# Small projection over four column strips, normalisations on ScalarE, a seventh place for first-layer expert weights

### Which function is being tuned?

```python
def trunk_layer(x, mod, p, init_state):
    shift1, scale1, gate1, shift2, scale2, gate2 = (mod[:, i, None, :] for i in range(6))
    h = layer_norm(x) * (1.0 + scale1) + shift1
    mixed, final_state = token_mixer(h, p, init_state)     # proj = h @ w_in, three mixers, merge, w_out
    x = layer_norm(DN_ALPHA * x + gate1 * mixed, p['ln1_g'], p['ln1_b'])
    h = layer_norm(x) * (1.0 + scale2) + shift2
    x = layer_norm(DN_ALPHA * x + gate2 * hier_moe(h, p), p['ln2_g'], p['ln2_b'])
    return x, final_state
# hier_moe: 4 groups of 8 experts, one group per token, its top 2 experts
# hid = silu(h @ w_e1) * (h @ w_e3);  y = (hid * gate) @ w_e2
```

### What was edited?

Four of the five token tiles are normalised by ScalarE, each one tile behind VectorE's statistics. The last modulation load comes as two halves with a semaphore each. The small projection's eight products over the contraction go to four column strips of 32 outputs, and the matmul that turned the result now also sums the strips. First-layer expert weights have a seventh place, in the memory of the residual `x1`; `x1` is stored to DRAM in the `out` stage and loaded again behind the last weights.

```diff
@@ first normalisation, SyncE
-            for m in MODS:
+            for m in MODS[:3]:
                 sp.dma_start(mod_at[m], A["mods"][m]).then_inc(got_mod[m], 16)
+            for f in range(2):
+                sp.dma_start(mod_at[3][:, 2048 * f:2048 * f + 2048], A["mods"][3][:, 2048 * f:2048 * f + 2048]).then_inc(
+                    got_last if f else got_mod[3], 16)
@@ ScalarE
             for t in range(NT):
                 act.wait_ge(vs.sem, vs.after("mv", t))
                 act.activation(rstd[:, t:t + 1], mv[:, t, 1:2], ACT.Sqrt, bias=col(E_LN)).then_inc(as_.step("sqrt", t), 1)
+                if t:
+                    act.wait_ge(vs.sem, vs.after("shift", t - 1))
+                    act.activation(x_sb[:, t - 1, :], x_sb[:, t - 1, :], ACT.Identity, scale=rstd[:, t - 1:t],
+                                   bias=shift[:, t - 1:t]).then_inc(as_.step("xn", t - 1), 1)
@@ VectorE, inside the loop over the token tiles, after bn_aggr
-            for t in range(NT):
-                dve.wait_ge(as_.sem, as_.after("sqrt", t))
-                dve.reciprocal(rstd[:, t:t + 1], rstd[:, t:t + 1]).then_inc(vs.step("rec", t), 1)
-                dve.wait_ge(vs.sem, vs.after("rec", t))
-                dve.tensor_scalar(x_sb[:, t, :], x_sb[:, t, :], mv[:, t, 0:1], rstd[:, t:t + 1], ALU.subtract,
-                                  ALU.mult).then_inc(vs.step("xn", t), 1)
+                if t:
+                    dve.wait_ge(as_.sem, as_.after("sqrt", t - 1))
+                    dve.reciprocal(rstd[:, t - 1:t], rstd[:, t - 1:t]).then_inc(vs.step("rec", t - 1), 1)
+                    dve.wait_ge(vs.sem, vs.after("rec", t - 1))
+                    dve.scalar_tensor_tensor(shift[:, t - 1:t], mv[:, t - 1, 0:1], -1.0, rstd[:, t - 1:t], ALU.mult,
+                                             ALU.mult).then_inc(vs.step("shift", t - 1), 1)
+            t = NT - 1
...
+            dve.tensor_scalar(x_sb[:, t, :], x_sb[:, t, :], mv[:, t, 0:1], rstd[:, t:t + 1], ALU.subtract,
+                              ALU.mult).then_inc(vs.step("xn", t), 1)
@@ TensorE, modulation product m
+                if m == 3:
+                    mod_rows(pe, 0, bank[5 + m // 2], mod_at[m], 4)
+                    pe.wait_ge(got_last, 16)
+                    mod_rows(pe, 4, bank[5 + m // 2], mod_at[m][:, 2048:4096], 4).then_inc(ps.step("mod", m), 1)
...
             pe.wait_ge(vs.sem, vs.after("xn", NT - 1))
+            pe.wait_ge(as_.sem, as_.after("xn", NT - 2))
@@ small projection, TensorE
-            for k in range(KD):
-                pe.matmul(bank[6][0:32, :], w_small[:, k, :], hT[:, k, P:T], start=(k == 0), stop=(k == KD - 1))
-                mm = pe.matmul(bank[7][0:32, 0:P], w_small[:, k, :], hT[:, k, 0:P], start=(k == 0), stop=(k == KD - 1))
+            for out, cs in ((bank[6][:, :], slice(P, T)), (bank[7][:, 0:P], slice(0, P))):
+                for k in range(KD):
+                    lo = 32 * (k % 4)
+                    mm = pe.matmul(out[lo:lo + 32, :], w_small[:, k, :], hT[:, k, cs], start=(k < 4), stop=(k >= 4))
...
+                        pe.wait_ge(v1.sem, v1.after("fold", 2))
                         for t in range(NT):
-                            mm = pe.transpose(bank[6][:, 32 * t:32 * t + 32], tr[0:32, tok(t)], ident[0:32, 0:32])
+                            mm = pe.matmul(bank[6][:, 32 * t:32 * t + 32], tr[:, tok(t)], spn[:, 0:32], start=True, stop=True)
@@ copies of it on ScalarE and VectorE; the matrix that folds the strips, VectorE
-            act.activation(tr[0:32, P:T], bank[6][0:32, :], ACT.Copy).then_inc(a1.step("st", 0), 1)
+            act.activation(tr[:, P:T], bank[6][:, :], ACT.Copy).then_inc(a1.step("st", 0), 1)
...
+            for i in range(2):
+                dve.tensor_tensor(spn[:, 32 * i:32 * i + 32], ident[:, 64 * i:64 * i + 32], ident[:, 64 * i + 32:64 * i + 64],
+                                  ALU.add).then_inc(v1.step("fold", i), 1)
+            dve.wait_ge(v1.sem, v1.after("fold", 1))
+            dve.tensor_tensor(spn[:, 0:32], spn[:, 0:32], spn[:, 32:64], ALU.add).then_inc(v1.step("fold", 2), 1)
@@ places for first-layer expert weights
-        (mT1_off + 24576, mT1_off + 32768), (rows_off + 8192, rows_off + 16384), (rows_off + 24576, rows_off + 32768)))]
+        (mT1_off + 24576, mT1_off + 32768), (rows_off + 8192, rows_off + 16384), (rows_off + 24576, rows_off + 32768),
+        (yA_off, yA_off + 8192)))]
...
+    slot1 = lambda x: x % 7 if x < NE else (x - NE + 4) % 6
+    in_slot = lambda x: [y for y in range(x + 1) if slot1(y) == slot1(x)]
@@ out stage, SyncE, for each token tile t
                 sp.dma_start(h2d[t * P:t * P + P, :], h2[:, t % 3, :]).then_inc(sent8[t % 3], 16)
+                sp.dma_start(x1d[t * P:t * P + P, :], x1[:, t, :]).then_inc(x1_sent, 16)
@@ expert units, SyncE
         def first_half(expert, x, i):
-            sp.wait_ge(pt_m.sem[("f1a", "f1")[i]], user_of(x - 6) + 1)
-            load_half(sp, EXPERT(expert), x % 6, i)
+            if x == 6:
+                sp.wait_ge(x1_sent, 16 * NT)
+            else:
+                sp.wait_ge(pt_m.sem[("f1a", "f1")[i]], user_of(in_slot(x)[-2]) + 1)
+            load_half(sp, EXPERT(expert), x, i)
...
-        for i in range(2):
-            for x in (NSTAT, NSTAT + 1):
-                first_half(expert_of(x), x, i)
+        assert NSTAT == 6
+        for x in (NSTAT, NSTAT + 1):
+            first_halves(expert_of(x), x)
...
         rest(NP)
+
+        sp.wait_ge(pt_m.sem["f1"], user_of([x for x in range(NE) if slot1(x) == 6][-1]) + 1)
+        for t in range(NT):
+            sp.dma_start(x1[:, t, :], x1d[t * P:t * P + P, :]).then_inc(got_x1[t], 16)
@@ final stage, VectorE
             def residual(t):
+                dve.wait_ge(got_x1[t], 16)
                 dve.wait_ge(p11.sem, p11.after("sum", t))
```

More of the change, by code:

```diff
@@ L192, in program @@
     rstd = sb("rstd", [P, NT])
+    shift = sb("shift", [P, NT])
     w_small_off = base0 + 12 * CW * 4 + 4 * CW * 4 + (2 * RAW * 4 + 31) // 32 * 32 + 2 * ((2 * CW * 4 + 31) // 32 * 32)
@@ L203, in program @@
     got_mod = [nc.alloc_semaphore(f"got_mod{i}") for i in range(4)]
+    got_last = nc.alloc_semaphore("got_last_mod_half")
     got_ws = nc.alloc_semaphore("got_w_small")
     vs = Steps(nc, "ln1_vector", [("zero", 0), ("cond", 0)]
-               + [(k, t) for t in range(NT) for k in (("p0", "p1") if t else ()) + ("stat0", "stat1", "mv")]
-               + [(k, t) for t in range(NT) for k in ("rec", "xn")]
+               + [x for t in range(NT) for x in [(k, t) for k in (("p0", "p1") if t else ()) + ("stat0", "stat1", "mv")]
+                  + ([("rec", t - 1), ("shift", t - 1)] if t else [])]
+               + [("rec", NT - 1), ("xn", NT - 1)]
                + [x for q in range(2) for x in [("modc", q), ("modc", 2 + q), ("scale", q)] + [("h", 4 * q + j) for j in range(3)]])
-    as_ = Steps(nc, "ln1_scalar", [("tanh", 0)] + [("sqrt", t) for t in range(NT)]
+    as_ = Steps(nc, "ln1_scalar", [("tanh", 0)] + [x for t in range(NT) for x in [("sqrt", t)] + ([("xn", t - 1)] if t else [])]
                 + [x for q in range(2) for x in [("row", q), ("row", 2 + q)] + [("hc", 4 * q + j) for j in range(4)] + [("h", 4 * q + 3)]])
@@ L274, in _ @@
                 dve.bn_aggr(mv[:, t, :], stats[:, t, :, :]).then_inc(vs.step("mv", t), 1)
-            for t in range(NT):
-                dve.wait_ge(as_.sem, as_.after("sqrt", t))
-                dve.reciprocal(rstd[:, t:t + 1], rstd[:, t:t + 1]).then_inc(vs.step("rec", t), 1)
-                dve.wait_ge(vs.sem, vs.after("rec", t))
-                dve.tensor_scalar(x_sb[:, t, :], x_sb[:, t, :], mv[:, t, 0:1], rstd[:, t:t + 1], ALU.subtract,
-                                  ALU.mult).then_inc(vs.step("xn", t), 1)
+                if t:
[5 more added lines that the diff above has]
+            t = NT - 1
+            dve.wait_ge(as_.sem, as_.after("sqrt", t))
+            dve.reciprocal(rstd[:, t:t + 1], rstd[:, t:t + 1]).then_inc(vs.step("rec", t), 1)
+            dve.wait_ge(vs.sem, vs.after("rec", t))
+            dve.tensor_scalar(x_sb[:, t, :], x_sb[:, t, :], mv[:, t, 0:1], rstd[:, t:t + 1], ALU.subtract,
+                              ALU.mult).then_inc(vs.step("xn", t), 1)
             for q in range(2):
@@ L300, in mod @@
                     pe.wait_ge(as_.sem, as_.after("row", m - 1))
-                mod_rows(pe, 0, bank[5 + m // 2], mod_at[m], KD).then_inc(ps.step("mod", m), 1)
+                if m == 3:
[3 more added lines that the diff above has]
+                else:
+                    mod_rows(pe, 0, bank[5 + m // 2], mod_at[m], KD).then_inc(ps.step("mod", m), 1)
             def columns(m):
@@ L382, in dve_scan @@
         return out + ([("sum", 0)] if d and b == 3 else [])
-    lab_v = [("pad", 0), ("prep", 0), ("prep", 1), ("prep", 2), ("st", 0), ("sm", 0), ("sm", 1), ("sm", 2), ("sm", 3), ("sm", 4), ("sm", 5)]
```

(36 more changed lines are left out.)

### What does the profiler show before the change?

One profiled execution on the slowest core, in us unless ns is written; L12 is line 12 of the kernel. 1 busy time (PEld: TensorE's weight loads), 2 busy tenths in 40 slices (PEclk: granted clock), 3 DMA queues, 4 the chain that ended last, 5 costly groups with the idle time before them and its releaser, 6 DMA issues. The chain is left out here.

```text
span 1313.1 us, 15161 instructions
## 1 busy us (share of the span) xinstructions
PE 1220.2 (93%) x5699; PEld 728.8 (56%) x5699; DVE 653.3 (50%) x1425; ACT 288.8 (22%) x591; POOL 127.0 (10%) x148
## 2 busy tenths in 40 slices
PE   3899999999999999999999999999999898899775
PEld 1455555556557678566666666665459533344332
DVE  5140366658825435245556675342777434243226
ACT  2200354336134324321111020111001001011002
POOL 0000000000000000000000424420300222122010
PEclk9999999999999999999999999999998999999888
DMA  9533332444022213032110212417519799999936
GB/s 370 233 106 117 129 128 83 174 145 94 28 63 54 78 23 104 1 105 84 56 63 25 96 49 94 179 58 208 212 48 389 267 411 420 420 420 419 411 148 251
DMA packets 64972, 221.97 MB, mean 169 GB/s; under 512 B 21390, under 2 KB 32286, under 8 KB 48254
## 3 DMA queue, kind: packets, MB, share of 16 engines
q1 hardware_dynamic: 59566, 209.39, 42.5%
q0 software_dynamic: 5184, 10.50, 2.1%
q10 hardware_dynamic: 144, 1.05, 0.2%
HBM read 211.52 MB, written 17.78 MB: 175 GB/s over the span
## 5 line engine op out<-in xcount | busy, mean ns | idle before, releaser
L505 PE MATMUL bank<-hT,ring 128*128 128x512 f32 x320 | 165.3, 598 | 0.0
L2943 PE MATMUL bank<-ew,xgT 128*64 128x512 f32 (+2 forms) x544 | 130.8, 622 | 17.9 <-DMA ew<-in_experts 16.1
L506 PEld LDWEIGHTS bank<-hT,ring 128*128 128x128 f32 x320 | 60.8, 190 | 76.5 <-issue 76.5
L2943 PEld LDWEIGHTS bank<-ew,xgT 128*64 128x64 f32 (+2 forms) x544 | 47.5, 144 | 98.3 <-issue 96.0
L981 PE MATMUL bank<-hT,ring 128*128 128x512 f32 x176 | 90.4, 595 | 3.0 <-DVE yA L1487 3.0
L1782 PE MATMUL bank<-hT,w_ab 128*128 128x512 f32 x160 | 81.9, 594 | 0.0
L2957 PE MATMUL bank<-ew,hidT 128*64 128x512 f32 (+2 forms) x272 | 67.4, 629 | 8.2 <-DMA ew<-in_experts 7.1
L2315 PE MATMUL bank<-w_out,mT 128*128 128x512 f32 x160 | 70.9, 604 | 3.2 <-PEq L1655 3.2
L506 PE MATMUL bank<-hT,ring 128*128 128x128 f32 x320 | 61.5, 274 | 0.0
L982 PEld LDWEIGHTS bank<-hT,ring 128*128 128x128 f32 x176 | 33.4, 190 | 42.1 <-issue 42.1
L3079 DVE SCALAR_TENSOR_TENSOR uh<-uh,bank 128x256 f32<-128x256 f32 x18 | 7.6, 421 | 97.8 <-ACT uh L3028 97.8
(11 more groups left out here) (521 smaller groups left out, 2175.7 us busy)
## 6 DMA issues: line engine op xcount, KB each, us to landing
ew<-in_experts SPq DMA_DIRECT2D x96, 1024.0 KB, 27.4
ring<-in_blocks SPq DMA_DIRECT2D x10, 2048.0 KB, 9.5
mhalf<-in_mods SPq DMA_DIRECT2D x16, 1024.0 KB, 5.1
w_p<-in_merge SPq DMA_DIRECT2D x14, 768.0 KB, 5.8
w_ab<-in_merge SPq DMA_DIRECT2D x10, 768.0 KB, 4.4
mstage<-in_mods SPq DMA_DIRECT2D x3, 2048.0 KB, 18.3
w_out<-in_w_out SPq DMA_DIRECT2D x1, 4096.0 KB, 15.0
rows<-mod_rows SPq DMA_DIRECT2D x8, 512.0 KB, 7.3
```

Of the source, the lines that this page charges most:

```text
L505: pe.matmul(lat[:, :], w, hT[:, k, P:T], start=(k == 0), stop=(k == KD - 1))
L506: mm = pe.matmul(ctx[:, 0:P], w, hT[:, k, 0:P], start=(k == 0), stop=(k == KD - 1))
L2943: mm = pe.matmul(bank[2 + n % 2][hs, :], xgT[:, n % 2, k, hs], ew1[w][k // 4][:, 512 * (k % 4):512 * (k % 4) + 512], start=(k == 0), stop= ...
```

### What were the times without the change?

| | before |
|---|---|
| median of three runs | 1314.59 us |
| the profiled execution's own time | 1314.85 us |
| its span in the profile | 1313.1 us |
| TensorE matmul busy | 1220.2 us (93%) |
| VectorE busy | 653.3 us (50%) |
| ScalarE busy | 288.8 us (22%) |
| granted TensorE clock, mean | 0.983 |
| waits of `L2943` (experts, first layer), most of them for weights | 17.9 us, 16.1 of them |

### What was expected?

Time was summed on the path of TensorE or the DMA: 1314.6 less 6.3 (small projection) and 4.5 us (expert weight stream), with 0 for the first normalisation, gave 1303.8 us, range 1299.5 to 1308.

### Did it help?

Faster: a run takes 0.59% less time than it did.

The changed kernel takes 1307.53 us (median of six runs, 1305.11 to 1309.93) against 1314.72 us (1312.75 to 1319.06) for the kernel before on the same chip: a ratio of 0.9941, with a 95% interval of 0.9923 to 0.9959. In us that is 7.2 less, with an interval of 5.4 to 10.1 (1314.7 times one minus the bounds). The profiled run of the changed kernel took 1305.11 us, the fastest of its six, with a span of 1303.3 us; before it was 1314.85 and 1313.1. So the pair of traces shows a gain of 9.8 us, more than the medians do.

The account below looks back on a forecast made before the run.

Parts of the forecast that it names:

- the small projection: Small projection on TensorE's path: four column strips take it from 10.2 us to 3.9, so 6.3 us off the path.
- the seventh place: Expert weight stream: the load of expert 6 (2.1 MB, 5 us) goes into the hole at 1020 to 1040, gaining 4.5 us.
- ScalarE's normalisations: First normalisation: tiles ready earlier, but TensorE's transposes stand behind the second modulation product, so 0 us.
- The residual's store and reload: Expert stage: the store (2.6 MB) mostly meets idle queues and the reload follows the last weights; no time in the sum.
- the strongest way to a slower kernel: Expert stream: 5.2 MB of residual traffic adds 12.5 us plus about 2 of waiting, giving 1318 us; chance of slower 0.03.

### Why was the prediction right in direction and a little high in size?

The prediction was 1303.8 us, 10.8 us less than before, with a range of 1299.5 to 1308. Measured were 1307.53 us and a gain of 7.2 us (5.4 to 10.1). The time lies inside the range, near its upper end; the forecast gain lies just above the interval.

**The main cause** of the gain is the small projection on the path of a busy TensorE. Its products write 32 output rows each; spread over four column strips they took 3.98 us where they had taken 10.19, and with this part alone the kernel took 1313.44 us against 1318.73 (ratio 0.9965, 0.9944 to 0.9986). That it is the larger part is read from the traces, 6.2 us against 3.4 for the seventh place; the times of the whole kernel, where the seventh place alone has a ratio of 0.9962, do not rank them. The prediction had 3.9 us for it, from the modulation product, which ran in the same pattern at 1.92 us for eight products of 512 columns, plus 1.5 us for a slow start. This step held: four further traces with the strips show 3.94, 3.95, 3.97 and 4.26 us. At full clock eight products of 512 columns took 1.92 us over four strips, against 6.9 on one (8 times the 0.86 us from 48.48 to 49.34), a factor of 3.6; with the slow start the whole step has 2.6. The Trainium skill, TensorEngine Tiling (Array Packing), section When to Use Tiling, pairs a left-hand free dimension of 32 with fourfold column tiling, and its section Theoretical Speedup gives "Up to 4×" for it. The 3.6 seen here agrees.

**Nothing from ScalarE's normalisations.** The prediction said 0 us, since the transposes stand behind a modulation product that waits for its weights in TensorE's order. The tiles were ready 2.3 us earlier and the transposes began 0.2 us earlier: 0.1 us because the load had landed earlier, and 0.1 because before, VectorE's last tile (26.84) was as late as the end of the product, so that the transposes began 1.97 us after its start and now 1.86. With this part alone the kernel took 1316.76 us against 1318.73 (ratio 0.9997, 0.9979 to 1.0015). This step held.

**The seventh place was over-sized.** This is the term of the sum that missed. The prediction gave 4.5 us for load 6, the first-layer weights of the seventh expert, going into a hole in the weight stream, the 20 us around the first expert unit in which it moved 95 and then 245 GB/s. The mechanism held: with seven places but load 6 held back to its old time, the expert units took 241.50 us and not 239.15, and the kernel 1316.03 us and not 1313.56 (ratios 0.9973 and 0.9953, whose intervals overlap, so this rests on the traces). The size was off: the traces of before and after differ by 3.4 us in this stage, and four traces with the early load average 3.3 us below four without.

The step counted nearly the whole 5 us of the load, since it took the hole as waiting throughout for unit 0 to free a place. It was so only in the second part. In the first, SyncE waited for the routing's order to issue the second-layer load of expert 5, and load 6 stands behind that. So load 6 went out only 4.8 us earlier than before, counted from the first unit (0.97 against 5.76 us after it), and found the load of expert 5 already moving. Between 2 and 8 us after the first transposes the stream moved 391 GB/s instead of 174, 1.3 MB more, and over the whole hole's second half 1.39 MB, 3.3 us at 420 GB/s, where the load has 2.1 MB.

The waits for weights did fall by 4.7 us (23.15 to 18.48), about what was forecast, but that is not the gain: TensorE spent 1.25 us of it on slower matmuls behind three of these waits (24.68 instead of 23.43 us), and the stage ended with the last weights, which landed 3.4 us earlier from the first transposes (228.18 against 231.56 us).

**The residual's store and reload** were expected to cost nothing, and the strongest way to a slower kernel was that they cost up to 12.5 us. In a kernel without them, which leaves the residual out of the last sum, the expert units took 239.57 us, with them 239.14 and 239.15. The reason given for the reload, that it follows the last weights, did not hold: it was issued 7.8 us before they landed, and still cost nothing that shows.

**What is left open.** The stages of the two traces sum to 9.8 us, the medians differ by 7.2 in one group of runs and by 4.9 in another (ratios 0.9941 and 0.9953). Part of this is which run was profiled: that of the changed kernel was its fastest of six. The executions of one kernel spread over 5 to 6 us in the first group of runs and over up to 12 in the later ones. One source of such spread was seen in two of eight traces, those of the kernel with load 6 held back and of the one without the residual's copies: a collision of VectorE and GpSimd with a lower clock behind it. From the start of the matmul that follows the wait for `modc` to that of the one that follows the wait for `yM`, the stretch around it, these two took 231.7 and 233.0 us, the six others 225.6 to 227.2: 4 to 7 us more. A second, smaller one was seen in two other traces, that of the seventh place alone and the second of the changed kernel: the modulation product in front of the transposes took 3.64 and 3.50 us instead of 1.92, behind waits of 1.16 and 1.17 us, where waits of 1.16 to 1.54 us in the six others were followed by 1.92. Why is open, as the granted clock reads 1.00 there in all eight. Whether the collision strikes the changed kernel more often than the kernel before was not tried. So a small loss outside the changed stages is neither shown nor excluded.

### What carries over to other kernels?

Matmuls with 32 outputs that sit on the path of a busy TensorE are worth spreading over column strips: the price of the pattern is best read from a place in the same kernel that already uses it. Before an engine's work is moved, look at what the waiting engine has queued in front of it: here tiles ready 2.3 us earlier bought 0.2 us. When a hole in a load stream is to be filled, look at what the issuing queue waits for in each part of it, and count the bytes that it already carries from the moment at which the load can really go out; that cut the 5 us of the load to about 3.4. Shorter waits are not the gain when matmuls behind them run slower; the landing of the last load is the better measure.

### What did the runs show of the hardware that was not expected?

VectorE's operation on 128x128 elements of the mLSTM normalisation (a TENSOR_SCALAR from and to the on-chip memory) took 340 ns in the median and 1959 ns at most, the long ones while GpSimd ran its TENSOR_TENSOR of 1.8 us. From the trace of the kernel with load 6 held back, that line alone:

```profile
L2167 DVE TENSOR_SCALAR h_f<-h_f,mv,rs x20: 334/340/1959, 765.2 to 781.3; 128x128 f32<-128x128 f32 x20
```

The long ones last about as long as one GpSimd operation; the five that started before the first of GpSimd's (765.2 to 766.2 us) took 339 to 345 ns each. The Trainium skill, SBUF — State Buffer, section SBUF: two separate sides, says that the port pair shared by the two engines is an exclusive lock held for a whole instruction, against VectorE operations in a 2-port mode or with two inputs in that memory; the trace agrees in the durations, but does not show the mode. A load that landed 1.5 us sooner after its issue (issued at 760.16 and ready at 766.36, against 759.82 and 767.52 in the changed kernel) was enough to move all four GpSimd operations onto VectorE's critical group of twelve. In the changed kernel part of them fell on the next four (3.20 us, against 1.11 with load 6 held back), so VectorE itself lost only 0.8 us over the sixteen; the rest of the loss is TensorE's.

TensorE's clock was low behind short waits. In the trace with load 6 held back the wait of 2.79 us was followed by matmuls at a granted clock of 0.50 from 775.4 to 780 us, the 1.2 GHz level. Sixteen matmuls took 7.41 us (775.46 to 782.87) against 4.41 behind a wait of 0.84 us (772.27 to 776.68), so that a wait 2 us longer cost TensorE about 5. The same is seen behind the waits for weights in the changed kernel: 64 matmuls of 128x512 took 9.78 us behind a wait of 5.73 us, with a clock of 0.50 in their first 4.8 us, and 7.07 us for a unit that had not waited.
